# Splitting an expert stage by rows, packing dense weights and interleaving gate projections in a two-block transformer kernel

## The diff under test

The second expert stage now counts each expert's rows: an expert with over 32 rows goes to items of 128 rows as before, one with 1 to 32 rows to a quad of four experts, as in the first block. Items run first, in a loop over pairs, then quads (at least 3). The 16 result gathers and their additions are laid beside the first two quads. Rows of quads are not stored: y_dram is filled beforehand with copies of a finite row, in nine writes behind the last nine dense jobs, and a token's small experts take a row of it with share 0. Expert weights of the second block, and all dense jobs, come from arrays packed per job, so that a partition's bytes are contiguous. In the second block uq, ukv and the gate chunks y.4 to y.7 (now with Sigmoid in the copy out of PSUM) are laid between the attention steps, ScalarE takes half of the modulated copies of xT4 and xT5, and the shared expert is laid between routing steps.

```diff
-ROWS_OF = {1: SLAB, 2: 128}
 EXPERTS = {1: E1, 2: E2}
-QUADS = (E1 + (S * TAKES[1] - E1) // SLAB + 3) // 4
-ITEMS = {1: QUADS + 1, 2: 2 * ((E2 + (S * TAKES[2] - E2) // 128 + 1) // 2) + 2}
+WHOLE = 64
+QUADS = {1: (E1 + (S * TAKES[1] - E1) // SLAB + 3) // 4, 2: E2 // 4}
+TILES = {1: QUADS[1] + 1, 2: WHOLE + QUADS[2] + 1}
+MAX_PAIRS = S * TAKES[2] // (SLAB + 1) // 2 + 1
...
+    two += [("y.4.0", A)] + probs("na", 0) + [("y.4.1", A), ("na.o.0", V)] + probs("na", 1)
+    two += [("y.5.0", A), ("na.o.1", V), ("na.yT.0", A), ("y.5.1", A), ("na.yT.1", A)]
...
+    two = y_jobs(0, 1, 3, 2)
+    two += [("uq", "w_uq_2", 0, 768, 2), ("ukv", "w_ukv_2", 0, 1024, 1)]
+    two += y_jobs(4, 5) + [("pna", "w_proj_na_2", 0, 1024, 4)]
+    two += y_jobs(6, 7) + [("pmla", "w_proj_mla_2", 0, 1024, 4)]
...
-                sp.dma_start(slot_of(job), A[src][0][:, c0:c0 + n].rearrange("(k p) n -> p k n", p=P))\
-                    .then_inc(E(f"weights_loaded{j % SLOTS}"), 16)
+                sp.dma_start(slot_of(job).rearrange("p k n -> p (k n)"), A[f"pack_{job}"]).then_inc(E(f"weights_loaded{j % SLOTS}"), 16)
...
+            def load_lane(n, g, j, e):
+                sp.dma_start(quad_w[:, g, j, :], A[f"w{n}_pack"][bass.ds(e, 1), :, 2048 * g:2048 * (g + 1)].rearrange("o p n -> p (o n)"))\
+                    .then_inc(E(f"moe{n}_quad_loaded{g}"), 16)
...
+                        e = sp.value_load(item_expert[0:1, bass.ds(k, 1)], min_val=0, max_val=E2 - 1)
+                        sp.dma_start(item_gate_up(s).rearrange("p k n -> p (k n)"), A["w2_pack"][bass.ds(e, 1), :, 0:4096].rearrange("o p n -> p (o n)"))\
+                            .then_inc(E(f"moe2_gate_up_loaded{s}"), 16)
                         if again:
 
-                            sp.wait_ge(E(f"moe{n}_down_made"), k)
-                        sp.dma_start(ring_down(s), down[bass.ds(e, 1)].rearrange("o (k p) n -> p (o k) n", p=P))\
-                            .then_inc(E(f"moe{n}_down_loaded{s}"), 16)
+                            sp.wait_ge(E("moe2_down_made"), k)
+                        sp.dma_start(item_down(s).rearrange("p k n -> p (k n)"), A["w2_pack"][bass.ds(e, 1), :, 4096:6144].rearrange("o p n -> p (o n)"))\
+                            .then_inc(E(f"moe2_down_loaded{s}"), 16)
 
                 load_pair(0, False)
+                sp.wait_ge(E("bank_filled"), last_use("shdown"))
+                sp.wait_ge(E("moe2_experts_listed"), 1)
+                for j in range(4):
+                    e = sp.value_load(item_base[0:1, j:j + 1], min_val=0, max_val=E2 - 1)
+                    load_lane(2, 0, j, e)
                 with sp.Fori(1, pairs) as i:
                     load_pair(i, True)
                 return pairs
...
+                if n >= len(jobs[1]) - 9:
+
+                    a = n - (len(jobs[1]) - 9)
+                    blocks = min(8, WHOLE + 1 - 8 * a)
+                    sp.dma_start(y_dram[8 * a * P:(8 * a + blocks) * P].rearrange("(b p) d -> p b d", p=P),
+                                 gateB[:, 1:2, :].broadcast_to([P, blocks, D])).then_inc(E("y_filled"), 16)
...
+                if n == 2:
+
+                    pool.wait_ge(E("moe2_rows_fetched0"), pairs * 16 + 16)
+                    pool.sem_inc(E("moe2_items_ended"), 1)
+                gather(0, f"moe{n}_quad_first_tokens", 1)
+                if n == 2:
+
+                    pool.wait_ge(E("moe2_result_stored0"), pairs * 16 + 32)
+                    pool.wait_ge(E("moe2_result_stored1"), pairs * 16 + 16)
+                    pool.sem_inc(E("moe2_items_ended"), 1)
+                    for t in range(2):
+                        pool.wait_ge(E("moe2_quad_rows_turned"), t + 1)
+                        gather(t + 1, "moe2_quad_tokens", t + 1)
+                        result_gathers(t)
...
+            y_columns(4, 0)
+            probs_turned("na", 0, HEADS, S)
+            y_columns(4, 1)
+            outputs("na", 0, na_v, HEADS, HD, S)
+            probs_turned("na", 1, HEADS, S)
+            y_columns(5, 0)
+            outputs("na", 1, na_v, HEADS, HD, S)
+            outputs_turned("na", 0)
+            y_columns(5, 1)
+            outputs_turned("na", 1)
...
+            linear("shgu.0", "shgu", tok(hT), 0)
+            ranked(2)
+            slabs_started(2)
+            experts_turned(2)
+            linear("shgu.1", "shgu", tok(hT), 1)
+            tokens_listed(2)
             for t in range(2):
                 pe.wait_ge(E("shared_hidden_ready"), t + 1)
                 turn(f"shT.{t}", [hid[:, t, f * P:(f + 1) * P] for f in range(2)])
             copied(pe, "shT.1")
             for n in range(2):
                 for t in range(2):
-                    linear(f"shdown.{n}.{t}", "shdown", lambda k, t: hidT[:, t, k, :], t, c0=512 * n, n=512)
-            routing(2)
-            experts_turned(2)
-            tokens_listed(2)
+                    linear(f"shdown.{n}.{t}", "shdown", lambda k, t: shared_hidT[:, t, k, :], t, c0=512 * n, n=512)
+            gates_listed()
             copied(pe, "shdown.1.1")
-            items(2)
+            pairs = items()
+            quads(2, pairs)
...
+                link(V.tensor_scalar(large, count, float(SLAB), None, ALU.is_gt))
+                link(V.tensor_scalar(small, count, 0.0, None, ALU.is_gt))
+                link(V.tensor_tensor(small, small, large, ALU.subtract))
+                link(V.tensor_scalar(whole, count, 1.0 / P, (P - 1.0) / P - 0.5 + 0.5 / P, ALU.mult, ALU.add))
+                rounded(whole)
+                link(V.tensor_tensor(whole, whole, large, ALU.mult))
+                link(V.tensor_copy(slabs_of(2)[:, 0:P], over(whole, [e_n, P])))
+                link(V.tensor_copy(slabs_of(2)[:, P:2 * P], over(small, [e_n, P])))
+                routed(2, "slabs")
...
+                link(V.tensor_tensor(is_large, start[:, 1:e_n + 1], start[:, 0:e_n], ALU.is_gt))
+                link(V.tensor_scalar(first_row, start[:, 0:e_n], float(P), 1.0, ALU.mult, ALU.add))
+                link(V.tensor_scalar(start_q, start_q, float(SLAB), float(WHOLE * P + 1), ALU.mult, ALU.add))
+                link(V.tensor_tensor(first_row, first_row, start_q[:, 0:e_n], ALU.subtract))
+                link(V.tensor_tensor(first_row, first_row, is_large, ALU.mult))
+                link(V.tensor_tensor(first_row, first_row, start_q[:, 0:e_n], ALU.add))
...
+                if n == 2:
+                    for t in range(2):
+                        step(t + 1)
+                        add_results(t)
+                with dve.Fori(2 * n - 1, quads_n + 1) as i:
+                    step(i)
+                dve.wait_ge(E(f"moe{n}_combined"), quads_n + 1)
...
+            quads(2, gs4[:, 8:16], modc[:, 16:24])
+            for t in range(2):
+                for half in range(2):
+                    o, g = shared[:, t, half * 512:(half + 1) * 512], gateB[:, 1, half * 512:(half + 1) * 512]
+                    link(V.tensor_tensor(o, bank[:, 4 + 2 * t + half, :], o, ALU.add))
+                    link(V.tensor_tensor(o, o, g, ALU.mult))
+                    link(V.tensor_tensor(x[:, t, half * 512:(half + 1) * 512], o, x[:, t, half * 512:(half + 1) * 512], ALU.add))
+                signal("out_ready")
...
+    for job, src, c0, n, k in [j for listed in plan_jobs() for j in listed]:
+        if job == "shgu":
+            w = np.concatenate([np.asarray(inputs["w_sh_gate_2"])[0], np.asarray(inputs["w_sh_up_2"])[0]], axis=1)
+        else:
+            w = np.asarray(inputs[src])[0][:, c0:c0 + n]
+        data[f"pack_{job}"] = np.ascontiguousarray(w.reshape(k, P, n).transpose(1, 0, 2).reshape(P, k * n))
```

More of the change, by code:

```diff
@@ L158, in plan_groups, with scores, probs, columns @@
     one += [("tokens1", V)] + [(f"gate.{i}", A) for i in range(4)]
-    two = [(f"xT4.{i}", V) for i in range(4)]
-    two += [(f"y.{c}.{t}", A) for c in range(8) for t in range(2)]
+    halves = (A, V)
+    def scores(name):
+        return [(f"{name}.s.{t}.{i}", V) for t in range(2) for i in range(4)]
+    def probs(name, t):
+        return [(f"{name}.p.{t}.{i}", A) for i in range(4)]
+    def columns(name, reader):
+        return [(f"{name}.{n}.{t}", reader) for t in range(2) for n in range(2)]
@@ L167, in plan_groups @@
+    two += [("y.5.0", A), ("na.o.1", V), ("na.yT.0", A), ("y.5.1", A), ("na.yT.1", A)]
     two += [(f"m{a}T.{t}.{i}", A) for a in "qk" for t in range(2) for i in range(2)]
[L168 to L173, removed]
+    two += columns("pna", V)
@@ L174, in plan_groups @@
     two += [(f"shdown.{n}.{t}", A) for n in range(2) for t in range(2)]
-    two += [("rank2", V), ("start2", V), ("items2", V), ("tokens2", V)]
+    two += [("gates2", V)]
     return [one, two]
@@ L482, in load_pair @@
[L482 to L487, removed]
+                            sp.wait_ge(E("moe2_first_rows_asked"), 1)
@@ L642, in gathers, with result_gathers @@
+            def result_gathers(t):
+                for k in range(TAKES[2]):
+                    q = t * TAKES[2] + k
```

(141 more changed lines are left out.)

1042 lines of the change are left out of this document (517 added, 525 removed).

## What the kernel has to compute

```python
        merged = (jax.nn.sigmoid(gate_na) * (y_na @ w_proj_na[l])
                  + jax.nn.sigmoid(gate_mla) * (y_mla @ w_proj_mla[l]))
        x = x + gate1 * (merged @ w_out[l])

        h2 = rms_norm(x, g_norm2[l]) * (1.0 + scale2) + shift2
...
    def expert_chunk(args):
        xc, gch = args
        hg = jnp.einsum('cd,edf->cef', xc, w_eg)
        hu = jnp.einsum('cd,edf->cef', xc, w_eu)
        a = jax.nn.silu(hg) * hu * gch[..., None]
        return jnp.einsum('cef,efd->cd', a, w_ed)

    routed = lax.map(expert_chunk, (tc, gc)).reshape(T, D)
    shared = (jax.nn.silu(t @ w_sg) * (t @ w_su)) @ w_sd
    return (routed + shared).reshape(B, S, D)
```

## The kernel as it stood

| what | value |
|---|---|
| median of 3 runs | 1619.62 us |
| the profiled execution | 1610.28 us, span 1608.3 us |
| TensorE matmul (PE) busy | 1250.0 us, 78% |
| VectorE, ScalarE, GpSimd busy | 492.4, 245.3, 291.6 us |
| DMA moved | 380.47 MB, mean 237 GB/s |
| chain that ended last | PE 45%, DMA 31%, DVE 15% |

### One profiled run, no edit

The page is one execution under the profiler, slowest core; times in us unless marked ns, Lnnn a source line. Parts: engine busy times, 40 slices in busy tenths (PEclk is TensorE's granted clock), DMA queues, the critical chain, the costliest instruction groups (busy, mean ns, idle before and its releaser), DMA issues.

```text
span 1608.3 us, 12711 instructions
## 1 busy us (share of the span) xinstructions
PE 1250.0 (78%) x4145; PEld 637.8 (40%) x4145; DVE 492.4 (31%) x987; ACT 245.3 (15%) x513; POOL 291.6 (18%) x249
## 2 busy tenths in 40 slices
PE   5979587686656659988888839889889888798870
PEld 3444544452212224447564424434434444344430
DVE  4989522321001032013713342222212222222216
ACT  2011312201000110015321101111111111111110
POOL 7999970000000000000000010000000000000004
PEclk9989588769878889996969859999989999899995
DMA  9895340089999994420403057898888888888847
GB/s 298 289 360 183 92 132 0 26 337 417 422 422 421 421 362 125 157 85 1 157 5 106 1 196 265 262 319 278 276 306 276 299 298 274 303 278 298 310 170 235
DMA packets 178148, 380.47 MB, mean 237 GB/s; under 512 B 20172, under 2 KB 111528, under 8 KB 165768
## 3 DMA queue, kind: packets, MB, share of 16 engines
q1 hardware_dynamic: 156776, 304.42, 52.9%
q0 software_dynamic: 15152, 53.14, 9.9%
q10 hardware_dynamic: 6192, 22.55, 3.4%
HBM read 354.39 MB, written 26.64 MB: 237 GB/s over the span
## 4 chain that ended last, share of the span: by engine, by line
PE 45%; DMA 31%; DVE 15%; SPq 3%; ACT 3%; issue 2%; POOL 0%; DVEq 0%; ACTq 0%; POOLq 0%
DMA wring<-in_w_exp_up 16%; PE bank L699 15%; PE bank L879 12%; DMA wring<-in_w_pack 10%; PE bank L865 5%; PE bank L710 2%; PE bank L739 2%; PE bank L835 2%; DVE wring L1740 2%; PE bank L856 1%; DMA PR<-y_dram,y_rows 1%; ACT PR L1121 1%; PE bank L728 1%; DMA PR<-in_mem 1%; DVE tmp L1321 1%
## 5 line engine op out<-in xcount | busy, mean ns | idle before, releaser
L879 PE MATMUL bank<-wring,qT 128*128 128x512 f32 x672 | 337.4, 661 | 77.3 <-DMA wring<-in_w_exp_up 72.0
L699 PE MATMUL bank<-wring,hT 128*128 128x512 f32 (+3 forms) x608 | 251.3, 578 | 15.4 <-DMA wring<-in_w_in 6.8
L879 PEld LDWEIGHTS bank<-wring,qT 128*128 128x128 f32 x672 | 139.3, 213 | 248.0 <-issue 248.0
L699 PEld LDWEIGHTS bank<-wring,hT 128*128 128x128 f32 x608 | 116.5, 203 | 146.9 <-issue 135.8
L622 POOL COPY token_now<-token_list 128x1 uint32 (+1 forms) x43 | 8.4, 195 | 896.6 <-PE bank L856 503.0
L1697 DVE TENSOR_TENSOR PT<-bank,PT 128x256 f32<-128x256 f32 x42 | 17.8, 425 | 467.5 <-ACT PT L1158 467.5
L865 PE MATMUL bank<-wring,PT 128*128 128x512 f32 x344 | 156.5, 598 | 2.6 <-ACT PT L1161 2.6
L818 PE MATMUL bank<-wring,qT 128*32 128x512 f32 x512 | 76.0, 749 | 51.4 <-DMA wring<-in_w_pack 49.9
L1687 DVE TENSOR_SCALAR qT<-bank,gs,modc 128x128 f32<-128x128 f32 x344 | 113.6, 403 | 5.0 <-PE bank L856 3.5
L606 POOL TENSOR_SCALAR wring<-wring,silc 128x1024 f32<-128x1024 f32 x32 | 93.6, 2926 | 12.6 <-DMA gateB<-in_b_ada 8.1
L865 PEld LDWEIGHTS bank<-wring,PT 128*128 128x128 f32 x344 | 62.6, 192 | 65.7 <-issue 62.8
(11 more groups left out here) (348 smaller groups left out, 1220.6 us busy)
## 6 DMA issues: line engine op xcount, KB each, us to landing
wring<-in_w_pack SPq DMA_DIRECT2D x96, 1024.0 KB, 20.1
wring<-in_w_exp_gate SPq DMA_DIRECT2D x42, 1024.0 KB, 9.3
wring<-in_w_exp_up SPq DMA_DIRECT2D x42, 1024.0 KB, 11.7
wring<-in_w_exp_down SPq DMA_DIRECT2D x42, 1024.0 KB, 7.4
wring<-in_w_in SPq DMA_DIRECT2D x12, 2048.0 KB, 14.6
y_dram<-PR ACTq DMA_DIRECT2D x43, 512.0 KB, 6.7
wring<-in_w_ada POOLq DMA_DIRECT2D x32, 512.0 KB, 4.3
wring<-in_w_out SPq DMA_DIRECT2D x4, 2048.0 KB, 10.4
```

Of the source, the lines that this page charges most:

```text
L699: mm = nc.tensor.matmul(b[:, 0:n], lhs(k, t), w[:, k, c0:c0 + n], start=(k == 0), stop=(k == nk - 1))
L879: mm = nc.tensor.matmul(bank[0:rows_n, 2, :], xT[:, s, k, 0:rows_n], ring_gu(s)[:, k, :], start=(k == 0), stop=(k == KD - 1))
```

## Timing with the edit

Change in run time: -16.6%.

| | before | after |
|---|---|---|
| median | 1618.88 us (4 runs) | 1350.38 us (4 runs, 1347.72 to 1357.09) |
| ratio | 1 | 0.8343 (0.8314 to 0.8373) |
| the profiled execution | 1610.28 us, span 1608.3 us | 1357.09 us, span 1355.2 us |
| TensorE matmul busy | 1250.0 us, 78% | 1054.8 us, 78% |
| DMA moved | 380.47 MB, mean 237 GB/s | 396.75 MB, mean 293 GB/s |

The kernel takes 268.5 us less. The prediction was 1420 us with a range of 1360 to 1480, so the direction was right and the range missed by 10 us.

A forecast was written before the change was run, and what follows sets the result against it. Bounds: the 599 us second expert stage, and TensorE's waits in the attention and routing stretches. 1620 - 147 (expert stage) - 35 (attention) - 15 (routing) - 5 (first block) = 1418 us; predicted 1420 us, range 1360 to 1480.

The forecast's parts named there:

- the expert stage: Second expert stage: tiles and groups 472 us against 599, and 20 us less for closing gathers; together 147 us less.
- the attention stretch: TensorE busy only 34 of 47 us at clock 0.64; gate projections, uq and ukv laid into waits take 35 us off.
- 26 tiles of 12.2 us: Second expert stage: 16 to 18 experts taken as small, leaving some 26 of 42 tiles, with 5 groups 472 us.
- with packed loads a tile takes 12.2 us: Tiles of the second expert stage: 12.2 us each with packed loads, clock a little under full, against about 14.3.
- groups of four at 31 us: Second expert stage: 5 groups of four small experts at 31 us each, from 30.9 us in the first expert stage.
- 20 us for the gathers beside them: Closing result gathers, 8 MB, moved beside the first two load-bound groups: cost some 20 us there.
- a tail of 10: End of the kernel: of the closing 51 us of result gathers a tail of about 10 us stays.
- 15 in the routing: Routing stretch, TensorE busy 12 of 41 us: shared products laid between the routing steps take 15 us off.
- 5 us in the first block: First block: packed dense loads take about 5 us off.
- writing 34 MB of y_dram costs little: Filling y_dram, 34 MB, runs while the queues are mostly idle and so costs little.
- The rival ending: Expert stage keeps 42 tiles plus 3 groups, y_dram writes delay dense weights 60 us: about 1650 us; chance of slower 0.03.

## Looking back

### Why the prediction was right in direction and short in size

**What moved the time.** The main cause is the split of the second expert stage by rows. With it undone alone (every active expert back in a tile of 128 rows, the result gathers behind the last tile) the kernel took 1474.26 us, a ratio of 0.9111 to the kernel before where the changed kernel has 0.8343. That is 124 of the 268.5 us, plus or minus 10. The traces show what it exchanges: 20 tiles more took 250 us, and the five groups of four that replace them take 172; the closing stretch, 52 us with the gathers alone in it, is 12 us once they run beside the groups. Behind the split come the packed loads of the remaining tiles (with strided loads 1388.08 us, 44 us more by the ratio, 33 in the tiles), the gate projections between the attention steps (put back ahead of them 1378.39 us, 31 more by the ratio, 23 in the dense stretch) and the shared expert between the routing steps (put back 1372.72 us, 31 more by the ratio, 20 in its own stretch of the trace). Each part was undone alone, so the four numbers need not add up, and some 23 + 20 of the 76 us that the dense stretch lost are placed. The rest of that stretch (the latent projections laid between steps, the split by row halves, the copies shared between two engines, the packed dense loads) was not taken apart.

**Two terms of the sum failed by about the same size: the expert stage, 147 us forecast and 171 measured, and the attention stretch, 35 forecast and 60 measured.** With either of them right and all else as measured, the kernel would have come to some 1375 us, inside the range of 1360 to 1480.

**Forecast: the expert stage loses 147 us. Measured: 171; the count of tiles was mis-sized.** The prediction took 16 to 18 experts as small and 26 tiles of 12.2 us. The count was in no row of the profile. The matmuls of the kernel after give 22 tiles and 5 groups, so 20 tiles went, not 16: 4 x 12.2 = 49 us more. The price of a tile missed the other way: 13.4 us, not 12.2, 26 us in 22 tiles. Together 26 x 12.2 = 317 against 295. That the term missed by 24 us and not by 49 is luck: one error hid half of the other. That four more small experts cost nothing in the groups is luck too, as five groups have room for 20.

**Forecast: with packed loads a tile takes 12.2 us, the waits all but gone. Half right.** With packed loads TensorE waits 23.2 us for the weights of the 22 tiles, against 45.5 with strided ones. The waits do not go further, since the 2 MB load of the next gate and up weights was issued 6 us after its buffer came free, behind a 1 MB load that waits for another product. With these two issued in the other order and nothing else changed, the load went out 0.8 us after its buffer came free, that wait fell to 2.9 us, a tile took 12.3 us and TensorE was busy 261 of 271 us (the kernel as a whole took 1332.66 us, 8 us less by the ratio, plus or minus 10). The 11.5 us that the prediction read from one tile that did not wait were real; that packing alone would bring all tiles near there was the error. The Trainium skill, DMA: Bandwidth & Descriptors, "Rules for kernel authors", says to issue a DMA early and wait for it late; these two runs agree, with 13.4 us for a tile in the one order and 12.3 in the other. Its "Specifications" put line rate at transfers of 512 B or more, by which the strided gate and up loads with runs of 1 KB would lose nothing by their length. In the tiles the strided loads moved 283 GB/s with the DMA engines busy 0.83 of the time and the packed ones 311 at 0.85, an estimated 341 and 366 GB/s of busy time, so some 7% was lost. Here the measurement decides against no loss, though the number of loads changed with the length and the two were not separated.

**Forecast: groups of four at 31 us, 20 us for the gathers beside them, a tail of 10. Right, term by term.** That made 155 + 20 + 10 = 185 us; the trace has 184. With the gathers put behind the last group (1358.85 us, not told apart from the changed kernel), the first two groups took 27.5 and 32.6 us instead of 36.9 and 41.7, so the gathers cost 18.5 us. The tail is 12 us, which leaves 153.5 for the groups.

**Forecast: 35 us in the attention stretch and 15 in the routing. Measured: 60 and 16; the attention term was mis-sized.** All idle time of TensorE in the attention stretch was 31 us before, of which 26 went. The other 34 us are busy time: for nearly the same count of matmuls (766 and 759) TensorE was busy 250.7 us before and 216.4 after, with the granted clock at 0.86 and at 1.00, the 2.4 GHz level. The prediction quoted the clock of 0.64 in the stretch's thinnest 47 us and gave its 35 us with no sum for what a higher clock gives back; that part alone was as large as the whole term. With the gate projections put back ahead of the attentions, the stretch took 248 us at a clock of 0.95, so they account for 26 of the 60; the other 34 were not taken apart. The clock fell where TensorE waited (0.57 in 41 us of the routing before the change, in which it was busy for 12) and stood at 1.00 where matmuls ran without a gap (654 to 723 us after the change). The Trainium skill, TensorE: Matmul & The Clock Gate, "What's actually happening", says that the throttled state is the default and activity releases it; the trace agrees, with these numbers.

**Forecast: 5 us in the first block, and writing 34 MB of y_dram costs little. Both fit, neither is shown.** The second block's dense part began 6 us earlier (597.0 against 602.9). In the six other kernels with this first block it began between 588.4 and 597.6 us, always earlier than before, so the gain varies by more than its size from one trace to the next, and nothing of it was taken back in a run. In the stretch where the writes run, TensorE waited for a DMA for 1.5 us in all, and that was a gather of rows:

```profile
PE bank L948 <- DMA PR<-xn_dram,token_now: 1.5, 1, 1.5
```

The writes were not taken out in a run.

**The rest of the miss.** The sum of the forecast was 202 us, the traces have 253: 24 more in the expert stage, 25 in the attention, 1 in the routing and 1 in the first block. The medians have 268.5, 15 more, because the profiled execution of the changed kernel, 1357.09 us, was the slowest of its four and that of the kernel before, 1610.28 us, lay 9 us under its median. The rival ending, that nearly all experts have over 32 rows and the y_dram writes hold the dense weights back, did not come about in either half: 20 tiles went, and TensorE did not wait for dense weights. Its 1650 us do not follow from its terms either: 512 + 93 + 20 us and a tail of 10 make 635 against 650 before, and with 60 more for the writes and 55 less elsewhere that is about 1610.

### What to carry to other kernels

When independent matmuls are laid into the waits of a dependent chain, count two gains: the idle time that they fill, and the busy time that the whole stretch loses when its granted clock rises (26 and 34 us in the attention stretch here). Where one queue fills a tile stage's buffers in program order, look at how long after its buffer came free a load is issued: a small load with a later wait ahead of a large one cost 24 us in 22 tiles of the trace here. Where the gain of a branch depends on data (here, how many experts have few rows), and the profile of the kernel before does not show that count, as it did not here, the range must be as wide as the count is unknown: 4 tiles were 49 us at the price forecast.

### What the runs showed of the hardware

In the tile stage the granted clock was lowest where waits for weights took the largest part of the time: 0.91 with strided loads (45.5 of 327.5 us) and 0.92 in the kernel before (72.0 of 605), against 0.96 to 0.98 in all variants with packed loads (at most 47.0 of 545.5), for the same 128x512 products. Among those it does not order them: the changed kernel had 0.96, and the kernel with the shared expert put back 0.98, with 295 us of tiles and 269 us busy in both. One core drew up to 421 GB/s in the groups of four from packed 1 MB loads, 4 in a row, with TensorE waiting for them, but 311 GB/s in tiles of the same bytes per expert at a DMA share of 0.85. With the loads reordered the tiles drew 334 GB/s, and there TensorE was busy 261 of 271 us, so their rate was no longer held down by late loads, and hardly by the DMA engines.
